# Summing the masked level products on TensorE in the projection stage of a hybrid decoder layer

## What was changed

For each head of each block, the eight masked products are no longer added by VectorE and then multiplied once by the values. TensorE multiplies each masked product by the values and accumulates the eight results in SD. The tile `asum` and its semaphore are gone, and `am` is guarded by the semaphore of the output products.

```diff
-        asum = sb("asum", [P, 2, P])
...
                 wait_pair_full(dve, (f"level{h}", b))
                 if n >= 2:
-                    dve.wait_ge(am_ready, n - 1)
+                    dve.wait_ge(ho_done, n - 1)
                 v.tensor_tensor(am[:, h % 2], heads(pair((f"level{h}", b)), NM), pick[:], ALU.mult)\
                  .then_inc(sa_free_dve, 1)
-                wait_pair_read(dve, use[f"level{h}", b])
-                if n >= 2:
-                    dve.wait_ge(ho_done, n - 1)
-                v.tensor_reduce(asum[:, h % 2, :], am[:, h % 2].rearrange("p m t -> p t m"), AX_X, ALU.add)\
-                 .then_inc(am_ready, 1)
...
             def output(b, h):
-                pe.wait_ge(am_ready, HG * b + h + 1)
+                wait_pair_read(pe, use[f"level{h}", b])
                 v = heads(row[:, b % 2, H_ROW["i"]:H_ROW["i"] + 512])
-                t.matmul(heads(SD[:])[:, h, :], asum[:, h % 2, :], v[:, h, :], start=False, stop=(h == HG - 1)).then_inc(ho_done, 1)
+                for m in range(NM):
+                    last = t.matmul(heads(SD[:])[:, h, :], am[:, h % 2, m, :], v[:, h, :], start=False,
+                                    stop=(h == HG - 1 and m == NM - 1))
+                last.then_inc(ho_done, 1)
```

More of the change, by code:

```diff
@@ L187, in project_hgrn_phase @@
         fg_hi_ready, fg_lo_ready = sem("fg_hi_ready"), sem("fg_lo_ready")
-        khat_ready, qe_ready, ke_ready, am_ready = sem("khat_ready"), sem("qe_ready"), sem("ke_ready"), sem("am_ready")
+        khat_ready, qe_ready, ke_ready = sem("khat_ready"), sem("qe_ready"), sem("ke_ready")
         hs_done = sem("hs_done")
```

## The program it belongs to

```python
def step(state, inp):
    qc, kc, vc, gc = inp
    b = jnp.cumsum(gc, axis=1)
    o_inter = jnp.einsum('bthk,bhkv->bthv', qc * jnp.exp(b), state)
    diff = b[:, :, None] - b[:, None, :]
    decay = jnp.exp(jnp.where(tri[None, :, :, None, None], diff, -jnp.inf))
    a = jnp.einsum('bthk,bshk,btshk->bhts', qc, kc, decay)
    o_intra = jnp.einsum('bhts,bshv->bthv', a, vc)
    b_last = b[:, -1]
    new_state = jnp.exp(b_last)[..., None] * state + jnp.einsum(
        'bshk,bshv->bhkv', kc * jnp.exp(b_last[:, None] - b), vc)
    return new_state, o_inter + o_intra
```

## Where the time went without the edit

| what | value |
|---|---|
| time, median of 3 runs (lowest to highest) | 3766.92 us (3763.57 to 3768.46) |
| the profiled execution's own time | 3761.64 us |
| its span | 3759.7 us |
| TensorE (PE) busy | 3408.5 us, 91% |
| VectorE (DVE) busy | 2052.4 us, 55% |
| ScalarE (ACT) busy | 1490.8 us, 40% |
| GpSimd (POOL) busy | 212.0 us, 6% |
| last product of the masked sum by the values starts at | 959.9 us |
| mean granted TensorE clock | 0.936 |

### Profiler output for the unedited kernel

How to read it: one execution, slowest core, us unless ns; L and a number is a source line. 1 busy time by engine, 2 the same in 40 slices (tenths; PEclk the granted TensorE clock), 3 DMA queues, 4 the chain that set the end, 5 groups by cost and what they waited for, 6 DMA issues and landing times. The chain is left out here.

```text
span 3759.7 us, 44974 instructions
## 1 busy us (share of the span) xinstructions
PE 3408.5 (91%) x17984; PEld 2946.7 (78%) x17984; DVE 2052.4 (55%) x2889; ACT 1490.8 (40%) x2022; POOL 212.0 (6%) x416
## 2 busy tenths in 40 slices
PE   8999999989678888788887997999999999999998
PEld 8999998888556666677677885888788878888887
DVE  3467677777477888888883333332333233324332
ACT  3344454444355656656654333222222232222221
POOL 0000010010211120010000110000000000000000
PEclk9999999999656889989988998999999999999999
DMA  4434333322100000000002443233323232333232
GB/s 169 151 121 141 129 125 126 112 101 73 49 21 21 18 14 11 18 11 11 5 3 94 157 153 123 101 119 112 117 101 120 104 124 99 120 107 123 94 119 90
DMA packets 83558, 338.80 MB, mean 90 GB/s; under 512 B 7328, under 2 KB 28448, under 8 KB 64928
## 3 DMA queue, kind: packets, MB, share of 16 engines
q1 hardware_dynamic: 76448, 315.06, 23.8%
q10 hardware_dynamic: 6912, 20.97, 1.4%
HBM read 274.60 MB, written 61.41 MB: 89 GB/s over the span
## 5 line engine op out<-in xcount | busy, mean ns | idle before, releaser
L1848 PE MATMUL ps_dense<-h_hi,wd_hi 128*128 128x512 f32 x1408 | 551.9, 392 | 33.3 <-DVE h_lo L1798 19.3
L1792 DVE TENSOR_TENSOR wd_lo<-wd_raw,wd_hi 128x2048 fp32r<-128x2048 f32 (+1 forms) x136 | 303.2, 2230 | 499.9 <-ACT wd_hi L1747 499.9
L1849 PE MATMUL ps_dense<-h_lo,wd_hi 128*128 128x512 f32 x1408 | 550.5, 391 | 0.0
L1850 PE MATMUL ps_dense<-h_hi,wd_lo 128*128 128x512 f32 x1408 | 550.5, 391 | 0.0
L657 PE MATMUL PJ<-w_hi,h_hi 128*128 128x342 f32 (+1 forms) x1280 | 418.0, 327 | 4.2 <-DVE w_lo L490 4.2
L1747 ACT ACTIVATE wd_hi<-wd_raw 128x2048 fp32r<-128x2048 f32 (+1 forms) x136 | 252.5, 1856 | 405.8 <-PE ps_dense L1870 234.4
L659 PE MATMUL PJ<-w_hi,h_lo 128*128 128x342 f32 (+1 forms) x1280 | 410.8, 321 | 0.0
L658 PE MATMUL PJ<-w_lo,h_hi 128*128 128x342 f32 (+1 forms) x1280 | 410.7, 321 | 0.0
L1313 PEld LDWEIGHTS SC<-V,pT 128*128 128x128 f32 x2176 | 312.9, 223 | 79.2 <-ACT pT L1051 79.2
L1313 PE MATMUL SC<-V,pT 128*128 128x64 f32 x2176 | 335.3, 310 | 42.7 <-ACT pT L1051 42.7
L1848 PEld LDWEIGHTS ps_dense<-h_hi,wd_hi 128*128 128x128 f32 x1408 | 266.2, 189 | 91.3 <-DVE h_lo L1798 19.7
(11 more groups left out here) (205 smaller groups left out, 6037.6 us busy)
## 6 DMA issues: line engine op xcount, KB each, us to landing
wd_raw<-in_w_gu SPq DMA_DIRECT2D x88, 1024.0 KB, 4.8
wd_raw<-in_w_down SPq DMA_DIRECT2D x40, 1024.0 KB, 4.8
w_raw<-in_w_in SPq DMA_DIRECT2D x20, 1368.0 KB, 6.3
w_raw<-in_w_in SPq DMA_DIRECT2D x20, 1352.0 KB, 6.1
row_h<-proj_d SPq DMA_DIRECT2D x16, 1024.0 KB, 8.2
proj_d<-stage SPq DMA_DIRECT2D x40, 342.0 KB, 5.3
proj_d<-stage SPq DMA_DIRECT2D x40, 338.0 KB, 3.7
row<-proj_d SPq DMA_DIRECT2D x16, 676.0 KB, 4.0
```

The costliest lines, as they stand in the source:

```text
L1792: nc.vector.tensor_tensor(w_lo[:, k % 2, w], w_raw[:, w], w_hi[:, k % 2, w].bitcast(F32), ALU.subtract).then_inc(w_lo_ready, 1)
L1848: nc.tensor.matmul(o, w_hi[:, f % 2, w], h_hi[:, c, :], start=(c == 0), stop=False)
L1849: nc.tensor.matmul(o, w_hi[:, f % 2, w], h_lo[:, c, :], start=False, stop=False)
L1850: last = nc.tensor.matmul(o, w_lo[:, f % 2, w], h_hi[:, c, :], start=False, stop=(c == KD - 1))
```

## On the chip

Change in run time: +2.2%.

The changed kernel takes 3842.76 us, the median of 4 runs (3840.16 to 3854.32), against 3765.24 us for the kernel before in the same comparison. The medians lie 77.5 us apart, 2.1%. The ratio of the mean times is 1.0221 with a 95% interval of 1.0184 to 1.0258; one run of the kernel before at 3748.50 us makes it larger than the ratio of the medians, and against the median of 16 further runs of that kernel, 3766.03 us, the difference is 77 us. By the two profiles, all of it lies in the projection stage. The last copy of the output tile SD by ScalarE, which ends TensorE's part of the stage, starts at 960.2 us before and at 1039.2 us after, 79.0 us later.

The account below looks back on a forecast made before the run. TensorE was taken to bound the first 965 us or so: 111 us of added products less 32 us of returned waits, +79 us on 3767, gave 3846 us, 8 times in 10 between 3820 and 3868.

Parts of the forecast that it names:

- TensorE sets the pace, VectorE's sum is hardly on the path: First 965 us or so: TensorE, busy 747.3 of 800 us, sets the length; little of 126 us removed VectorE work counts.
- The later stages stay as they are: After the first 965 us or so: no work of this kind there, so no change in time.
- The added products cost 111 us, 0.248 us each: On TensorE: 448 more fp32 products, priced like the level products (756 records, two each, 93.8 us), all lengthening the stage.
- 32 us come back from two waits: TensorE's waits for the reduced tile (17.5 us) and VectorE ahead of key-value products (14.9 us) mostly vanish, about 32 us.
- the new wait for the masked product: On TensorE, replacing the wait for the reduced tile: rarely the last wait, since dense products lie between; no size given.
- The sum: Whole kernel: 111 us added less 32 us given back, +79 us, from 3767 to 3846 us.
- the lowest sum that was given terms: Low end: 111 us added less 53 us, nearly all of TensorE's idle time, gives +58 us.
- The other side: Added products cost 0.124 us each, 56 us; some 60 us idle returns; near 3763 us. Chances: faster 0.02, within 0.2% 0.02.

## Afterwards

### Why the prediction was right, and where two of its terms were off

The main cause: the change puts 448 more fp32 products of 128x128 by 128x128 on TensorE, the engine that sets the length of the projection stage and was already busy for 747 of the 800 us between 100 and 900 us. "TensorE's part of the stage" is here the time from 100 us to the last copy of the output tile SD. With the products added alone, VectorE's sum being kept, it became 86.5 us longer and the kernel some 82 us slower. The whole change made it 79.0 us longer and the kernel 77 us slower.

**TensorE sets the pace, VectorE's sum is hardly on the path.** Right. With VectorE relieved of its 64 reductions and TensorE's products left at one per head, 125 us of VectorE work went away and TensorE's part of the stage became 11.0 us shorter.

**The later stages stay as they are.** Right: from the end of that part to the end of the kernel it is 2799.5 us before and 2800.7 us after.

**The added products cost 111 us, 0.248 us each.** Too high; they cost 100.4 us of TensorE's busy time, 0.224 us each. The forecast divided the busy time of a group of seven level products by seven (93.8 us for 54 groups of seven). But the end of the last matmul of a group stands once for the whole group, and it is not repeated when products are added to a group. In the changed kernel a group's 14 records span 1.73 us and one record is 275 ns long, so the starts are (1.73 - 0.275) / 13 = 0.112 us apart, and two records to a product make 0.224 us. Kernels with one, four and eight products per head gave busy times of 23.2, 66.6 and 124.9 us, which is 0.226 and 0.228 us per added product. The Trainium skill, "TensorE: Matmul & The Clock Gate", section "Wait — 56ns, not 53.3ns?", gives 55.6 ns from start to start for 128 columns at the full clock. The Trainium skill, "FP8 and Floating Point Precision", section "TensorE Precision Notes", says that true FP32 takes four passes through the array. An estimate from the two pages is 4 x 55.6 = 222 ns, and this case's 224 ns agrees; the trace shows two records to a product and not the passes themselves.

**32 us come back from two waits.** This is the step that failed. TensorE's idle time fell by only 13.9 us, from 58.5 to 44.6 us. The wait ahead of the key-value products gave back nothing: 14.9 us before, 15.7 us after, 15.0 us with one product per head. The forecast took it for VectorE's load, because the row names VectorE. In fact VectorE was idle itself at all three places, for 7.67, 1.79 and 3.94 us before and for 11.43, 7.39 and 9.08 us after. It waited to begin a step that needs ScalarE's logarithm (the split of the logarithm of the gates), and the step that TensorE waited for comes behind that one in program order. Moving the split one stretch of dense work later in the changed kernel cut the wait to 1.4 us and took the kernel to 3819.57 us.

The wait for VectorE's sum gave back 12.0 of its 17.5 us, but VectorE's relief alone accounts for 7.3 of them (10.2 us were left with one product per head). Three long waits make most of it. Each was 5.3 us long before, 3.4 us without the 2 us reduction, 3.7 us with the added products but the sum kept, and 1.8 us with both. The seven added products of the head before, 7 x 0.224 = 1.6 us, run where TensorE used to wait. What was left of this wait came from ScalarE's logarithm too: it was 0.0 us with the split moved. The forecast called the new wait for the masked product rarely the last; it was so three times, for 5.5 us.

**The sum.** It was +79 us, and the medians differ by 77 us. That closeness is luck, because two errors cancelled. By the trace it should read 100.4 us of added products, less 7.6 us of busy time in other groups (92.9 us in all), less 13.9 us of idle time, 79.0 us. The forecast had 10.6 us too much on one side and, on the other, gave back 32 us where the trace shows 21.5. It had no term for the 7.6 us. More than half of that is the clock: leaving out the products with the values, TensorE was busy at 1.2 GHz, half of full speed, for 29.5 us before and for 20.2 us after. An estimate from these two numbers is (29.5 - 20.2) / 2 = 4.6 us. What shortened the other groups by the remaining 3 us was not isolated. The stated range began at 3820 us, 5 us below the lowest sum that was given terms (+58, which is 3825 us).

**The other side**, an added product at half the price and all idle time returned, did not come: the price was 0.224 us, not 0.124 us, and 44.6 of 58.5 us of idle time stayed.

### What to carry to other kernels

Work moved from an engine that is busy for 70% of the stretch to one at 93% is paid nearly in full, however much the first is relieved: here 125 us of VectorE work bought 7.5 to 11 us, and 448 products on TensorE, 100 us of busy time, cost 86.5 us. Before counting a wait as a gift, look at what the engine that ends it was doing just then; if it stood idle too, follow it one step further back, as its load is not what sets the wait. Price added pipelined instructions by the distance between starts within a group, not by the group's busy time over its count.

### What the runs showed of the hardware

A wait on TensorE cost more than its own length, as the clock had fallen when work began again. In the changed kernel TensorE stood idle for 6.00 us ahead of one of the groups of key-value products, until 885.5 us. It then worked at 0.50 of full speed, 1.2 GHz, and was back near 2.4 GHz in the third row. Windows (length, busy PE, PEld, DVE, ACT, POOL, granted clock, DMA share, GB/s):

```profile
882.00:885.40 3.40, 0.00 (x0) 0.00 (x0) 1.86 (x3) 1.46 (x3) 0.00 (x0) 0.84 0.20 77
885.40:890.00 4.60, 4.49 (x18) 4.52 (x19) 4.60 (x5) 0.00 (x0) 0.00 (x0) 0.50 0.21 40
890.00:895.00 5.00, 5.00 (x36) 4.98 (x35) 0.42 (x3) 1.48 (x2) 0.00 (x0) 0.89 0.94 384
```

With the split of the logarithm moved later in VectorE's order, the same key-value products after an idle time of 0.46 us ran at the full clock:

```profile
862.90:867.00 4.10, 4.09 (x29) 4.10 (x30) 3.12 (x2) 3.50 (x4) 0.00 (x0) 1.00 0.08 29
```

The eight records of these products took 2.05 us in the one and 1.13 us in the other. This fits what the Trainium skill says in "TensorE: Matmul & The Clock Gate", section "What's actually happening": "the default state is throttled, and activity releases the throttle."

A shorter wait did not always spare the clock. Beside one near 140 us, these are the stretches in which the changed kernel worked at 1.2 GHz: behind the three waits ahead of key-value products (6.03, 3.66 and 6.00 us), and behind two waits of 1.85 and 1.81 us ahead of products with the values. After a third wait of 1.81 us, at 991.7 us, the clock stayed at 1.00.

```profile
194.50:198.20 3.70, 3.70 (x15) 3.70 (x16) 3.70 (x2) 0.00 (x0) 0.00 (x0) 0.50 0.00 0
454.20:457.60 3.40, 3.40 (x15) 3.40 (x14) 1.49 (x5) 0.00 (x0) 0.00 (x0) 0.50 0.00 0
885.50:891.10 5.60, 5.59 (x22) 5.60 (x23) 4.91 (x6) 0.00 (x0) 0.00 (x0) 0.50 0.33 99
696.60:699.90 3.30, 3.30 (x17) 3.30 (x17) 0.38 (x2) 0.57 (x1) 0.00 (x0) 0.50 0.97 334
792.20:795.50 3.30, 3.30 (x18) 3.30 (x17) 0.00 (x0) 1.42 (x7) 0.00 (x0) 0.50 0.93 342
```

That is 12.7 us of work at half the clock behind the first three waits and 6.6 us behind the other two, of which half, an estimated 6.3 and 3.3 us, would not have been needed at full speed. Moving the split removed or shortened all five waits and took 8.9 us off TensorE's busy time, which agrees roughly. In that kernel only the slow stretch near 140 us is left, which all six kernels have. From there on the clock was 1.00 to the end of TensorE's part of the stage:

```profile
144.00:1013.20 869.20, 846.43 (x5973) 827.89 (x5972) 464.73 (x567) 360.11 (x547) 45.46 (x62) 1.00 0.30 106
```
